# Hybrid decoder step on one core: the last projection cut along the inner dimension, four column blocks at once

**Profile.** The page is one execution under the profiler, slowest core; times in us unless marked ns, Lnnn a source line. Parts: engine busy times, 40 slices in busy tenths (PEclk is TensorE's granted clock), DMA queues, the critical chain, the costliest instruction groups (busy, mean ns, idle before and its releaser), DMA issues.

```text
span 2530.1 us, 51036 instructions
## 1 busy us (share of the span) xinstructions
PE 2460.1 (97%) x20963; PEld 2160.2 (85%) x20963; DVE 1491.6 (59%) x1666; ACT 1017.3 (40%) x1832; POOL 341.7 (14%) x134
## 2 busy tenths in 40 slices
PE   8999999999999999999999999999999988889999
PEld 7999999999999999999999988999999633345565
DVE  5666565565665334455698887877667556543211
ACT  4111112112111222777745467777555344431111
POOL 4332323323321112000000000000000022210000
PEclk9999999999999999999999999999999999999999
DMA  5323333323323333323577777787889899999995
GB/s 157 84 83 100 83 83 87 93 81 88 84 82 100 98 112 95 109 88 115 181 267 259 255 281 260 249 284 253 293 305 315 308 421 421 410 344 387 377 319 216
DMA packets 373255, 520.54 MB, mean 206 GB/s; under 512 B 16553, under 2 KB 311858, under 8 KB 354610
## 3 DMA queue, kind: packets, MB, share of 16 engines
q1 hardware_dynamic: 314434, 461.55, 53.0%
q10 hardware_dynamic: 58528, 56.45, 6.5%
q0 software_dynamic: 128, 0.26, 0.0%
HBM read 483.46 MB, written 34.75 MB: 205 GB/s over the span
## 4 chain that ended last, share of the span: by engine, by line
PE 80%; DVE 6%; ACT 5%; DMA 5%; issue 2%; SPq 1%; POOL 0%; ACTq 0%; DVEq 0%; POOLq 0%
PE psum L117 25%; PE psum L1304 14%; PE psum L125 12%; PE psum L1968 7%; PE psum L1312 7%; PE psum L2043 3%; PE psum L1355 3%; ACT w_raw L1062 2%; DVE h_keys_turned L1247 2%; DMA w_raw<-in_w_in_b_dram 2%; DMA w_raw<-in_w_kv_dram 2%; PE psum L2003 1%; PE psum L1320 1%; DMA ring<-in_cache_v_dram 1%; PE psum L2022 1%
## 5 line engine op out<-in xcount | busy, mean ns | idle before, releaser
L1304 PE MATMUL psum<-x_hi,w_hi 128*128 128x272 f32 x2048 | 433.5, 293 | 4.6 <-ACT work L133 4.6
L117 PE MATMUL psum<-x_hi,w_hi 128*128 128x272 f32 x2048 | 427.3, 289 | 2.2 <-DVEq L451 2.2
L117 PE MATMUL psum<-x_lo,w_hi 128*128 128x272 f32 x2048 | 426.3, 290 | 0.0
L1304 PE MATMUL psum<-x_lo,w_hi 128*128 128x272 f32 x2048 | 425.4, 289 | 0.0
L1304 PEld LDWEIGHTS psum<-x_hi,w_hi 128*128 128x128 f32 x2048 | 321.4, 189 | 21.3 <-issue 21.2
L117 PEld LDWEIGHTS psum<-x_hi,w_hi 128*128 128x128 f32 x2048 | 321.7, 190 | 2.7 <-issue 2.3
L1304 PEld LDWEIGHTS psum<-x_lo,w_hi 128*128 128x128 f32 x2048 | 321.3, 188 | 0.0
L117 PEld LDWEIGHTS psum<-x_lo,w_hi 128*128 128x128 f32 x2048 | 321.1, 188 | 0.0
L1247 DVE STREAM_TRANSPOSE h_keys_turned<-h_ring 128x1024 f32<-128x1024 f32 x256 | 299.8, 1215 | 22.2 <-PE psum L1355 15.1
L404 POOL TENSOR_TENSOR w_raw<-w_raw,params 128x2048 f32<-128x2048 f32 x63 | 243.5, 3865 | 505.3 <-DMA w_raw<-in_w_in_a_dram 505.3
L1312 PE MATMUL psum<-x_hi,w_lo 128*128 128x272 f32 x2048 | 284.1, 294 | 0.0
(11 more groups left out here) (222 smaller groups left out, 2986.9 us busy)
## 6 DMA issues: line engine op xcount, KB each, us to landing
h_ring<-in_cache_k_dram SPq DMA_DIRECT2D x256, 512.0 KB, 6.5
ring<-in_cache_v_dram SPq DMA_DIRECT2D x128, 1024.0 KB, 9.0
w_raw<-in_w_in_a_dram SPq DMA_DIRECT2D x64, 1024.0 KB, 6.2
w_raw<-in_w_kv_dram SPq DMA_DIRECT2D x16, 2048.0 KB, 13.0
w_raw<-in_w_in_b_dram SPq DMA_DIRECT2D x15, 2048.0 KB, 8.4
w_raw<-in_w_out_a_dram SPq DMA_DIRECT2D x16, 1024.0 KB, 5.6
wo_raw<-in_w_out_b_dram SPq DMA_DIRECT2D x8, 2048.0 KB, 12.0
ring<-in_w_out_b_dram SPq DMA_DIRECT2D x16, 1024.0 KB, 7.0
```

Of the source, the lines that this page charges most:

```text
L117: pe.matmul(out[:, g, 0:GT], m.WH[s][:, k * P:(k + 1) * P], x[:, k * T + g * GT:k * T + (g + 1) * GT], start=(k == 0 and x is xh), stop=Fa ...
L1304: pe.matmul(psum[n % 2][:, g, 0:GT], m.WH[n % 2][:, k * P:(k + 1) * P], x[:, k * T + g * GT:k * T + (g + 1) * GT], start=(k == 0 and x is ...
```

**Old kernel.**

| | before |
|---|---|
| time, median of 3 runs (lowest to highest) | 2534.2 us (2530.16 to 2534.91) |
| profiled execution: its time, its span | 2531.89 us, 2530.1 us |
| TensorE, VectorE, ScalarE, GpSimd busy | 97%, 59%, 40%, 14% of the span |
| head part: first prompt scores to first projection matmul | about 2002 to 2234.6 us |
| projection part: first projection matmul to the end of the span | 2234.6 to 2530.1 us |
| loads, each and median time to landing | value page 1024 KB, 9.0 us; weight pair of blocks 2048 KB, 12.0 us |

**Reference program.**

```python
def diff_output(o, z, subln_g, lam_init, w_out):
    B, T = o.shape[:2]
    o = rms_norm(o, subln_g) * (1.0 - lam_init)
    return (o.reshape(B, T, ATTN_DIM) * jax.nn.silu(z)) @ w_out
...
            q, z = diff_query(xp, pos_p, norm_b[j], w_in_b[j], q_norm[j])
            xp = xp + diff_output(diff_attn_prompt(q, k_p, v_p, lam_full), z, subln_w[j], lam_init, w_out_b[j])
            q, z = diff_query(xs, pos_s, norm_b[j], w_in_b[j], q_norm[j])
            xs = xs + diff_output(diff_attn_sample(q, k_s, v_s, k_past, v_past, lam_full), z, subln_w[j], lam_init, w_out_b[j])
```

**Patch.** The projection is no longer done block by block over all 16 inner tiles. A chunk is now two inner tiles by 512 columns of the weights (1 MB, in two rows of 2 KB for each partition instead of 16 rows of 1 KB), and eight chunks make a quad of four column blocks that are summed in four PSUM banks at once. There are 32 chunks; the weights go through four slots of 1 MB (before: two of 2 MB), in raw, high and low form. Each head has eight pages beside it instead of nine, so that 64 pages instead of 56 go beside the first 24 chunks, three, three and two a chunk. The residual is loaded straight into the output tile and the sum is written over it; the four blocks of a quad are added when the quad is complete, and turned one in each of the next four chunks. In the last quad the last two chunks are done block by block, so that the four results come one after the other; their stores still share the one buffer `rows`. The first chunk needs fewer earlier results before its high part can be made. The numbers of matmuls and of bytes stay as they were.

```diff
-    HP = 9
-    BPS = [5] * 8 + [4] * 4
+    HP = 8
+    QUADS, IN_QUAD, CHUNKS, WIDE = 4, 8, 32, 512
+    PAGES_IN_CHUNK = [3, 3, 2] * 8
...
-    DONE = len(BPS)
-    TILES_AFTER = {DONE + 1: [2, 1, 2, 1], DONE + 2: [1, 2, 1, 1], DONE + 3: [1, 1, 2, 1]}
+    DONE = len(PAGES_IN_CHUNK)
+    LAST = CHUNKS - 2
+    TILES_IN_CHUNK = {DONE + 2: 3, DONE + 3: 3, DONE + 4: 3, DONE + 5: 3}
...
-        xr = [after_heads[:, s * SEQ:(s + 1) * SEQ] for s in range(2)]
-        x2 = [after_heads[:, 1024 + s * SEQ:1024 + (s + 1) * SEQ] for s in range(2)]
+        x2 = [after_heads[:, b * SEQ:(b + 1) * SEQ] for b in range(4)]
...
-        raw, lo = [raw0[:, :], raw1[:, :]], [lo0[:, :], lo1[:, :]]
+        raw, lo = ([t[:, s * 1024:(s + 1) * 1024] for s in range(4)] for t in (raw0, lo0))
+        hi = [wh[0][:, 1024:2048], wh[1][:, 0:1024], wh[1][:, 1024:2048], wh[0][:, 0:1024]]
...
+        def turn_bank(b):
+
+            return {13: OUT, 14: TRN}.get(b, PWT)
+
+        def turned_in(n):
+
+            return 4 * (n // IN_QUAD - 1) + n % IN_QUAD if n >= IN_QUAD and n % IN_QUAD < 4 else -1
+
+        def parts_at(j):
+
+            return ([0], [1], [2], [3], [4], [5, 6], [7], [8])[j]
...
+                k, col = c % IN_QUAD * 2, c // IN_QUAD * WIDE
+                sp.dma_start(raw[c % 4].rearrange("p (k n) -> p k n", k=2),
+                             wout.rearrange("(k p) n -> p k n", p=P)[:, k:k + 2, col:col + WIDE]).then_inc(w_in[c % 4], 16)
...
+            def split_hi(c):
+
+                if c < CHUNKS:
+                    chunk_landed(act, c)
+                    chunk_used(act, c - 4)
+                    if c == 1:
+                        act.wait_ge(osq_sum, H - 1)
+                    if c == 2:
+                        act.wait_ge(normed, H - 1)
+                    if c == 3:
                         act.wait_ge(yl_ready, H - 1)
-                    act.activation(tiles(wh[n % 2][:, :]), columns(raw, n), ACT.Copy).then_inc(hi_ready, 1)
...
+                    act.activation(hi[c % 4], raw[c % 4], ACT.Copy).then_inc(hi_ready, 1)
...
+            def add_x(b):
+
+                dve.wait_ge(block_done, b + 1)
+                dve.wait_ge(x_in, 64 * (b // 4 + 1))
+                dve.tensor_tensor(x2[b % 4], m.PS[:, A + b % 4, :], x2[b % 4], ALU.add).then_inc(x2_ready, 1)
...
-            early = KT - 2
-            ORDER = ([(0, k, x) for k in range(early) for x in range(2)] + [(1, k, 0) for k in range(early)]
-                     + [(0, k, x) for k in range(early, KT) for x in range(2)] + [(1, k, 0) for k in range(early, KT)])
+            ORDER = ([(0, b, k, x) for b in range(4) for k in range(2) for x in range(2)]
+                     + [(1, b, k, 0) for b in range(4) for k in range(2)])
...
+                    if at_k == 0 and n and not low and k == 0 and x == 0:
+                        pe.wait_ge(x2_ready, 4 * (n // IN_QUAD - 1) + b + 1)
+                    if low and b == blocks[0] and k == 0:
                         pe.wait_ge(lo_ready, n + 1)
...
+                    w = (lo if low else hi)[n % 4][:, k * WIDE + b * P:k * WIDE + (b + 1) * P]
+                    last = pe.matmul(m.PS[:, A + b, :], w, (yh, yl)[x][:, (at_k + k) * SEQ:(at_k + k + 1) * SEQ],
+                                     start=(at_k + k == 0 and not low and x == 0), stop=(at_k + k == KT - 1 and low == 1),
+                                     skip_group_check=True)
...
+            for b in range(4):
+                for n in range(LAST, CHUNKS):
+                    project(n, 0, 1, [b])
+                use_tile(used)
+                used += 1
+                if b:
+                    turn_x2(NP - 5 + b)
```

More of the change, by code:

```diff
@@ L1431, in attend_and_project @@
     FIRST = H * HP
-    DONE = len(BPS)
-    TILES_AFTER = {DONE + 1: [2, 1, 2, 1], DONE + 2: [1, 2, 1, 1], DONE + 3: [1, 1, 2, 1]}
-    STARTS = [FIRST + sum(BPS[:n]) for n in range(DONE + 1)]
-    assert STARTS[DONE] == NV and DONE + 4 == NP and sum(map(sum, TILES_AFTER.values())) == KT
+    DONE = len(PAGES_IN_CHUNK)
+    LAST = CHUNKS - 2
+    TILES_IN_CHUNK = {DONE + 2: 3, DONE + 3: 3, DONE + 4: 3, DONE + 5: 3}
+    STARTS = [FIRST + sum(PAGES_IN_CHUNK[:n]) for n in range(DONE + 1)]
+    assert STARTS[DONE] == NV and DONE == IN_QUAD * (QUADS - 1) and sum(TILES_IN_CHUNK.values()) + QUADS == KT
     with ExitStack() as ctx:
@@ L1449, in attend_and_project @@
             pass
[L1450 to L1452 removed]
+        heads_home = sb("heads_home", [P, 4 * 1024])
         after_heads = sb("after_heads", [P, 3 * 1024])
@@ L1475, in attend_and_project @@
         page_in = [sem(f"page_in{s}") for s in range(NR)]
-        pair_in, x_in = [sem(f"wo_in{s}") for s in range(2)], [sem(f"x_res_in{s}") for s in range(2)]
+        w_in, x_in, chunk_done = [sem(f"wo_in{s}") for s in range(2)] + one.x_in[2:4], sem("x_res_in"), sem("wo_chunk_done")
         hi_ready, lo_ready, block_done, x2_ready = sem("wo_hi_ready"), sem("wo_lo_ready"), sem("wo_done"), sem("x2_ready")
@@ L1533, in turned_at, with freed_in @@
             return v
+        def freed_in(n):
+            if n < DONE:
+                return STARTS[n + 1] - 1
+            return NV - 1 + sum(TILES_IN_CHUNK.get(x, 0) for x in range(DONE, n + 1))
         @block.sync
@@ L1545, in load_pair, with load_x @@
                     sp.wait_ge(two.last_out, 64)
[L1546 to L1550, removed]
-                sp.sem_inc(granted, 1)
[L1552 to L1561, removed]
+                chunk_used(sp, c - 4)
+                sp.sem_inc(granted, 1)
+                k, col = c % IN_QUAD * 2, c // IN_QUAD * WIDE
+                sp.dma_start(raw[c % 4].rearrange("p (k n) -> p k n", k=2),
+                             wout.rearrange("(k p) n -> p k n", p=P)[:, k:k + 2, col:col + WIDE]).then_inc(w_in[c % 4], 16)
+            def load_x(quad):
+                if quad == 0:
+                    sp.wait_ge(o_done, H)
+                    for f in range(2):
+                        sp.wait_ge(one.x1_out[f], 16 * (KT // 2 + 1))
+                after(sp, turned, 4 * quad)
+                for b in range(4):
+                    sp.sem_inc(granted, 1)
+                    sp.dma_start(x2[b].rearrange("p (g t) -> p g t", g=G),
+                                 grouped(d["x_scratch"][4 * quad + b])[:, :, 0:GP]).then_inc(x_in, 16)
             def load_page(n):
@@ L1579, in _ @@
                 load_page(n)
[L1580 to L1583, removed]
+                if n == FIRST - 2 * NR:
+                    for c in range(4):
+                        load_chunk(c)
+                if n == FIRST + NR:
                     load_x(0)
[L1585 to L1591, removed]
+                for c in range(4, CHUNKS):
+                    if n == freed_in(c - 4) + NR:
+                        load_chunk(c)
+                for quad in range(1, QUADS):
+                    if n == freed_in(IN_QUAD * quad + 3) + NR:
+                        load_x(quad)
         @block.gpsimd
@@ L1727, in slow_step @@
                 if r is not None:
-                    if j == 4 and r:
+                    if 4 in parts_at(j) and r:
                         norm_o(r - 1)
-                    if j == 8:
+                    if 8 in parts_at(j):
                         if r:
@@ L1734, in slow_step @@
                             split_hi(0)
[L1735 to L1740, removed]
+                elif n == 0 and q == 0:
+                    split_hi(1)
+                    norm_o(H - 1)
+                    split_hi(2)
+                elif n == 2 and q == 0:
+                    split_y(H - 1)
             def block_step(n, j):
@@ L1746, in block_step @@
                     else:
-                        split_hi(n + 1)
-                if j == 2:
-                    store(n - 1)
+                        split_hi(n + 2)
+                if j == 1:
+                    store(turned_in(n))
             def seq_step(i, p):
@@ L1775, in _ @@
                 if r is not None:
-                    head_step(r, j)
+                    for k in parts_at(j):
+                        head_step(r, k)
                 else:
@@ L1789, in _ @@
             act.activation(pr[:, 0:HC * NT], ost[:, :], ACT.Square).then_inc(fin_sq, 1)
-            block_step(DONE, 2)
+            block_step(DONE, 1)
             act.wait_ge(fin_sum, 1)
             rsqrt(act, fin_r, 0, m.PS[:, OUT, 0:H * NT], VD, m, rlast)
-            for n in range(DONE + 1, NP):
+            for n in range(DONE + 1, LAST):
                 block_step(n, 0)
-                block_step(n, 2)
-            store(NP - 1)
+                block_step(n, 1)
+            for b in range(NP - 4, NP):
+                store(b)
             act.wait_ge(s_copied, 1)
@@ L1893, in block_step @@
                         split_lo(0)
[L1894 to L1899, removed]
+                    elif n % IN_QUAD == 0:
+                        for b in range(4):
+                            add_x(4 * (n // IN_QUAD - 1) + b)
```

(42 more changed lines are left out.)

101 lines of the change are left out of this document (46 added, 55 removed).

**Predicted.** It took full DMA engines to bound the head part and gapless TensorE the projection part. Summed, 17 + 2 - 8 - 1 - 2 = 8 us less gives 2526 us, range 2515 to 2537.

**Effect.** About level: a run takes 0.47% less time than it did.

| | before | after |
|---|---|---|
| time, median of 10 runs each (lowest to highest) | 2532.74 us (2524.13 to 2539.78) | 2520.41 us (2513.57 to 2522.07) |
| ratio after to before, 95% interval | | 0.9953 [0.9942, 0.9965] |
| span of the profiled execution | 2530.1 us | 2518.4 us |
| head part: first page matmul to first projection matmul | 2001.0 to 2234.6: 233.6 us | 1999.5 to 2216.9: 217.4 us |
| page stretch: from there to the last page | 215.8 us | 223.0 us |

The kernel is about 12 us faster (0.47% of 2532.7). In the profiled executions the four stretches make 10.2 us; another 1.5 us lie ahead of 2000 us, where nothing was changed (the head part began between 1997.5 and 2002.6 us in the eleven profiled executions shown here). One launch of the kernel before, beside the first four experiments, took 2970.37 us at a granted clock of 0.754; the ratios leave it out.

The account below looks back on a forecast made before the run.

Parts of the forecast that it names:

- The head part gets 20 us of load time back, of which 17 count, since the DMA engines set its pace: Head part: 8.4 MB less at 421 GB/s is 20 us; 17 counted, as some head steps wait for their softmax.
- this chain at 24 us for nine pages: Head part: a head's chain allows nine pages in 24 us, against about 29 us for an average head.
- About 2 us of the wait before the first projection matmul go: Handover to projection: high part of weights is made earlier, so about 2 of 3.93 us go; the rest gates head 6.
- Eight more pages cost 8 us of TensorE: Projection part: matmuls and bytes stay, a page costs 0.97 us of TensorE, so eight more cost 8 us.
- 1 us of stalls from loads, quad boundaries hidden: Projection part: loads keep up at about 385 GB/s, 1 us of stalls allowed; quad-end additions hide behind the low matmuls.
- The last stores cost 2 us, as they share one buffer: Very end: each store waits for the one before to land, so the last starts about 2 us later.
- The new form itself is worth nothing: Projection: no gain of its own in the sum beyond about 2 us of the wait before the first projection matmul.

Follow-up runs that it names:

- the first four experiments: New form with nine pages a head, 0.9955; kernel before with ninth page's load cut, 0.9987, or its matmuls cut, 1.0003; kernel after with ScalarE's step ahead, 0.9939.

**Why the prediction was right, and where it was wrong.**

The main cause of the gain is the head part, where TensorE waits for others: it went from 233.6 to 217.4 us, and the page stretch behind it, where TensorE has no gap, grew only from 215.8 to 223.0. The move of one page a head alone, with the old form of the projection, gives three quarters of the 12 us: head part 14.0 us shorter, page stretch 8.3 longer, time ratio 0.9964 [0.9951, 0.9976]. The new form of the projection alone, with nine pages a head, gives about as much, 11 us, by another way: 4.0 us in the head part and 4.3 in the page stretch, ratio 0.9955 [0.9938, 0.9972].

Together they gave 0.9953 and not the sum, 0.9919: some 8 us are missing. The traces show two parts of the overlap. The wait of 1.76 us for the softmax sum in the page stretch goes by either half alone, so the second half has nothing left to take there. And the new form alone had its first three matmul intervals at 0.22 to 0.31 us before they fell to 0.43, while with eight pages they were slow from the start. The wait before the first projection matmul is no part of it: the new form cut it by 1.9 us in both cases, from 3.93 to 2.02 with nine pages and from 6.08 to 4.18 with eight. The rest of the overlap stays open.

The forecast was 2526 us, 8 less than before; measured were 2520.4, about 12 less. Point by point:

- *The head part gets 20 us of load time back, of which 17 count, since the DMA engines set its pace.* The size was near (14.0 us alone, 16.2 with the new form), the mechanism was not the one named. With nine pages a head, 7.3 MB less of loads shortened the head part by 1.9 us and left a head at 28.2 us, the matmuls of those pages away shortened it by none, and both cuts together took 3.5 us off the time. So, by elimination, a head with nine positions (steps of the head, a page beside each) is held by its own chain of steps. The prediction had put this chain at 24 us for nine pages, from a window in which 15 pages went by in 40 us; the two heads around that window took 26.5 and 27.4 us. With eight positions, one page nearly empty, a head took 25.2 us, and 25.7 with all pages full.

  The loads ran at about 422 GB/s in both kernels (12.0 MB in 28.5 us, 10.8 MB in 25.7 us), at a DMA share of 1.02, and with nine pages they did not set the pace. They did bind in one place: in the head beside which 2 MB of weights are loaded, 31.0 us in the kernel after and 25.4 with 7.3 MB less in the head part; that cut took some 8 us off the kernel after.

  Of the 16.2 us, 12.4 are busy time of TensorE that went (196.8 to 184.4 us), but that work alone is not the reason, since with only the ninth pages' matmuls away TensorE waited 12.2 instead of 5.9 us for pages. Whether it is the number of positions, the two merged steps, or that 16 pages of a sequence are now exactly two heads and the two softmax schedules keep one phase (intervals of 25 to 26 us instead of 23.7 to 32), was not separated.
- *About 2 us of the wait before the first projection matmul go.* This step failed. With nine pages a head the new form did it (3.93 to 2.02 us), but with eight the wait was 4.18 us (6.08 with eight pages in the old form). Page 63 is now the last of both a head and a sequence, and ScalarE has the high part of head 6 queued behind a copy that waits for the sequence's last matmuls. With that one step put ahead of the copy the wait was 0.39 us and the time 2513.5 us (ratio 0.9939; its interval [0.9922, 0.9955] still touches that of the kernel after). In its profiled execution head part and page stretch were 5.3 and 2.4 us shorter.
- *Eight more pages cost 8 us of TensorE.* The size was near, the reading too short: 8.3 us with the old form, 7.2 for the whole change, 11.5 beside the new form alone. With the pages, half a sequence's small softmax matmuls move over too (1.5 us busy), and in the old form the wait of 1.76 us fell away at the same time and hid it. The 7.2 are low by 1.8 us, since 12 of the 44 transposes of the page stretch (6.6 us busy before, 4.8 after) now lie behind it.
- *1 us of stalls from loads, quad boundaries hidden.* TensorE waited for no load and no addition in the page stretch. This held, and was worth 0 instead of 1.
- *The last stores cost 2 us, as they share one buffer.* It did not happen. The end took 8.2 us, against 8.9 in the profiled execution before and 7.8 in the five other kernels with the old form, so in the new form (8.1 to 8.3 in its five kernels) it is 0.3 to 0.5 us longer. A store landed 2.2 us after its issue there, against the 6.6 us under load that the step started from, and the four stores were issued 4.3, 4.3 and 3.0 us apart, so the buffer was always free.
- *The new form itself is worth nothing.* That was not said but is in the sum, where only the 2 us of the first wait stand for it. Alone it gave 11 us, so it is the largest term missed. In the kernel before, with only the first block's high weights started early, the first wait fell from 3.93 to 1.00 us, the matmuls behind it followed 0.23 instead of 0.43 us apart, which together put TensorE 4.0 us ahead, and the time was 5 us less (0.9980 [0.9971, 0.9989]). So the start of the projection is worth about 5 of the new form's 11 us. The rest was not traced to a cause: with the old order of the start put back into the new form, nine pages a head, the ratio was 0.9963 [0.9949, 0.9976], but the first wait stayed short at 1.33 us, so that this kernel separates nothing. Two smaller waits changed: that of the softmax sum, 1.76 us before, absent with the new form (but also with the pages moved alone), and that for the sample rows' squares, 2.67 us before, 1.29 with the new form alone and 0.9 after (but also 1.53 with the first block alone changed). What the rows of 2 KB did on their own no run shows; TensorE waited for no load in the page stretch.

The matmuls' spacing is what the Trainium skill, TensorE: Matmul & The Clock Gate, section "What's actually happening", states of two levels, 1.2 and 2.4 GHz; this trace agrees, with 0.43 and 0.23 us for the same matmul on either side of 2224 us.

So the forecast's direction and range held, partly by luck: the gain of 11 us that the new form gives alone was left out, and so was the overlap of some 8 us between the two halves, and these errors have opposite signs.

**What to carry to other kernels.**

- A full resource is not yet the limit. Before sizing a gain by it, look at whether the other engines' chain is as long; a cut of the load alone, with everything else in place, told in one run that it was (7.3 MB for 1.9 us). The same cut in the kernel after took some 8 us off, most of it in the one head beside which weights are loaded: which limit holds has to be asked for each unit, and again after the change.
- When the number of steps a unit has changes, look where each engine's deferred work lands in its in-order queue. Two periods that used to miss each other (nine pages a head, 16 a sequence) can coincide (eight and 16), and a copy that waits for one engine then holds up work that another waits for.
- Two changes that each gain can take the same wait away. Their gains are then not to be added: 0.9964 and 0.9955 gave 0.9953.
- A stall in front of dense matmul work can cost more than its length, as the matmuls behind it run at the lower clock: 2.9 us less of wait put the kernel 4.0 us ahead.

**What the runs showed of the hardware.**

- Over windows of 26 us the DMA engines moved 421 to 424 GB/s at a share of 1.02 in most of the head part, before and after; in the page stretch their share was 1.01 at 381 GB/s without a wait of TensorE. Neither figure told a limit: at 421 to 424 GB/s with nine pages a head, 7.3 MB less of loads shortened the head part by 1.9 us only. The Trainium skill, DMA: Bandwidth & Descriptors, section "Where 436 GB/s comes from", puts the ceiling of the ports at 435 GB/s; this trace agrees, with 424 as the highest rate of a window of 26 us in the two kernels (single slices of less than 1 us read up to 486).
- A store of 256 KB landed in 6.6 us beside the page loads and in 2.2 us at the quiet end. For a term at the end of a kernel the latency is better read there.
- After a wait of 4.18 us TensorE ran at half clock (0.43 us a matmul, granted clock 0.60 on average from 2217 to 2223 us) and was back at 0.23 us at 2224.2 us, 7.3 us after the first matmul. After a wait of 2.02 us, in the new form with nine pages, the matmuls fell to 0.43 us from the fifth on. After waits of 1.33 us and less, in three of the kernels, the first matmuls of that place ran at 0.23 us. The length of one wait does not decide it alone: behind waits of 1.84 and 1.76 us for the softmax sum the matmuls were 0.43 us apart at a granted clock of 0.50 in one kernel (the old form with its first block started early) and 0.23 us apart in the other (the kernel before).
